# SSD and attention encoder, one core: the sum of squares of y over the head pairs, added by a transfer that GpSimd issues

**Trace summary.** How to read it: one execution, slowest core, us unless ns; L and a number is a source line. 1 busy time by engine, 2 the same in 40 slices (tenths; PEclk the granted TensorE clock), 3 DMA queues, 4 the chain that set the end, 5 groups by cost and what they waited for, 6 DMA issues and landing times.

```text
span 2127.1 us, 30983 instructions
## 1 busy us (share of the span) xinstructions
PE 2083.0 (98%) x12412; PEld 1774.5 (83%) x12412; DVE 1074.4 (51%) x1880; ACT 799.7 (38%) x1943; POOL 883.1 (42%) x676
## 2 busy tenths in 40 slices
PE   8999999999999999999999999999999999999997
PEld 7888887788888888877888887888888888888885
DVE  4104332598898889887602223154333414542446
ACT  4123122465564656653322211143324323432353
POOL 5533332232333332225733332664454445544543
PEclk9999999999999999999999999999999999999998
DMA  5221112466666566566421111322131223122213
GB/s 188 90 71 53 51 50 77 151 153 150 149 154 150 146 154 164 139 163 195 159 68 50 51 50 57 113 65 69 52 96 59 59 61 95 57 60 81 67 51 119
DMA packets 214316, 211.96 MB, mean 100 GB/s; under 512 B 24764, under 2 KB 173532, under 8 KB 214173
## 3 DMA queue, kind: packets, MB, share of 16 engines
q1 hardware_dynamic: 206541, 182.20, 28.3%
q0 software_dynamic: 7632, 27.79, 6.9%
HBM read 168.19 MB, written 12.21 MB: 85 GB/s over the span
## 4 chain that ended last, share of the span: by engine, by line
PE 51%; DVE 3%; issue 1%; ACT 0%; DMA 0%; POOL 0%; DVEq 0%; POOLq 0%
PE bank L246 25%; PE bank L301 9%; PE bank L647 6%; PE bank L2485 2%; PE bank L2513 2%; PE bank L1140 2%; PE bank L2496 2%; PE bank L1166 1%; DVE acc L1013 1%; PE bank L1204 1%; DVE acc L1017 1%; PE bank L520 0%; DVE acc L1007 0%; DMA R<-macc_dram 0%; PE bank L2557 0%
## 5 line engine op out<-in xcount | busy, mean ns | idle before, releaser
L246 PE MATMUL bank<-Hh,Wh 128*128 128x512 f32 (+1 forms) x1936 | 652.8, 343 | 4.8 <-ACT R L1342 1.5
L246 PE MATMUL bank<-Hl,Wh 128*128 128x512 f32 (+1 forms) x1936 | 640.6, 337 | 0.0
L246 PE MATMUL bank<-Hh,Wl 128*128 128x512 f32 (+1 forms) x1936 | 566.4, 336 | 1.2 <-DMA Wl<-Wraw 1.1
L190 POOL TENSOR_SCALAR Wh<-Wraw 128x1024 fp32r<-128x1024 f32 x164 | 176.3, 1075 | 742.2 <-issue 555.9
L246 PEld LDWEIGHTS bank<-Hh,Wh 128*128 128x128 f32 x1936 | 367.0, 190 | 52.9 <-issue 12.7
L193 POOL TENSOR_TENSOR Wl<-Wraw,Wh 128x1024 fp32r<-128x1024 f32 x164 | 404.8, 2468 | 13.7
L246 PEld LDWEIGHTS bank<-Hl,Wh 128*128 128x128 f32 x1936 | 367.3, 190 | 37.0 <-issue 1.7
L246 PEld LDWEIGHTS bank<-Hh,Wl 128*128 128x128 f32 x1936 | 348.3, 190 | 40.0 <-DMA Wl<-Wraw 1.6
L371 DVE TENSOR_TENSOR acc<-bank,acc 128x512 f32<-128x512 f32 x240 | 164.0, 690 | 163.3 <-PE bank L301 150.4
L216 POOL TENSOR_SCALAR Wl<-Wraw 128x1024 fp32r<-128x1024 f32 x53 | 68.4, 1291 | 371.8 <-DMA Wraw<-in_ssd_w_in_dram 107.9
L301 PE MATMUL bank<-Wh,Mh 128*128 128x512 f32 x384 | 151.8, 395 | 6.4 <-DVE acc L371 6.4
(11 more groups left out here) (269 smaller groups left out, 3495.2 us busy)
## 6 DMA issues: line engine op xcount, KB each, us to landing
Wraw<-in_na_w_in_dram SPq DMA_DIRECT2D x80, 512.0 KB, 3.7
Wraw<-in_ssd_w_in_dram SPq DMA_DIRECT2D x57, 512.0 KB, 4.0
Wl<-Wraw POOLq DMA_DIRECT2D x53, 512.0 KB, 4.8
Wraw<-in_w_out_dram SPq DMA_DIRECT2D x48, 512.0 KB, 3.3
R<-acs_dram SPq DMA_DIRECT2D x16, 1536.0 KB, 7.5
Wraw<-in_w_mem_kv_dram SPq DMA_DIRECT2D x32, 512.0 KB, 3.9
R<-gs_dram SPq DMA_DIRECT2D x32, 128.0 KB, 3.5
R<-R SPq DMA_DIRECT2D x32, 128.0 KB, 3.4
```

The costliest lines, as they stand in the source:

```text
L190: pool.tensor_scalar(Wh[:, s, :], Wraw[:, s, :], 1.0, 1.0, ALU.mult, ALU.mult).then_inc(pool_c, 1)
L246: mm = pe.matmul(DB[h.k % 2][:, 0:t1 - t0], w[:, k, :], x[:, k, t0:t1], start=(i == 0), stop=(i == 3 * KC - 1))
```

**Old kernel.**

| | before |
|---|---|
| median of 3 runs | 2127.89 us (2126.92 to 2128.8) |
| the profiled execution, its time | 2128.9 us |
| its span | 2127.1 us |
| TensorE busy (PE) | 2083.0 us, 98% |
| VectorE busy (DVE) | 1074.4 us, 51% |
| ScalarE busy (ACT) | 799.7 us, 38% |
| GpSimd busy (POOL) | 883.1 us, 42% |
| VectorE's addition of squares (L1873) | 14 times, 949 / 952 / 1798 ns (min / median / max), first at 481.6 us, last at 925.8 us |

**Task.**

```python
def ssd_branch(h, ...):
    ...
    y = (y_fwd + y_bwd + d_skip[:, None] * xs).reshape(b, t, BRANCH_WIDTH)   # 2048 columns
    y = rmsnorm(y * jax.nn.silu(z[..., :BRANCH_WIDTH]), norm_g)
    ...

def rmsnorm(x, g):
    y = xf * lax.rsqrt(jnp.mean(xf * xf, axis=-1, keepdims=True) + EPS)
```

**Modification.** VectorE's addition is gone. GpSimd issues, once a step and behind its splitting of the unit with the index `unit_index(n + 1) + 1`, a transfer that adds z (the squares of pair n) to `pre.sq`; it first waits for the squares and for the adding transfer before. The semaphore of the sums counts in 16s now. `unit_index(n)` is `dense_index(n)` plus two for each step m < n with `out_in(m)`; `out_in` holds for m = 2, 4, ..., 14. In step 14 one unit of output weights is loaded, in step 15 another, and two more follow behind the steps.

```diff
             def gpsimd(pool):
                 chain(pool, "pool")
 
-                for _ in range(unit_index(PAIRS) - 4 + 2):
+                def add_squares(n):
+                    pool.wait_ge(sq_done, n + 1)
+                    if n > 1:
+                        pool.wait_ge(sq_summed, 16 * (n - 1))
+                    pool.dma_start(pre.sq, z, accum_op=ALU.add).then_inc(sq_summed, 16)
+
+                behind = {unit_index(n + 1) + 1: n for n in range(1, LAST)}
+                for u in range(4, unit_index(PAIRS) + 2):
                     split_unit_by_dma(pool)
+                    if u in behind:
+                        add_squares(behind[u])
...
                     if n == LAST:
-                        act.wait_ge(sq_summed, n - 1)
+                        act.wait_ge(sq_summed, 16 * (n - 1))
                         take_spans(act, z, ACT.Silu)
...
                         if n > 1:
-                            act.wait_ge(sq_summed, n - 1)
+                            act.wait_ge(sq_summed, 16 * (n - 1))
                         take_spans(act, z, ACT.Silu)
...
                     segment()
-                    if n > 1:
-                        dve.wait_ge(sq_done, n)
-                        if n > 2:
-                            dve.wait_ge(sq_summed, n - 2)
-                        dve.tensor_tensor(pre.sq, pre.sq, z, ALU.add).then_inc(sq_summed, 1)
...
                 def squares():
                     pe.wait_ge(sq_done, PAIRS)
-                    pe.wait_ge(sq_summed, LAST - 1)
+                    pe.wait_ge(sq_summed, 16 * (LAST - 1))
```

**Effect.** New time over old: 1.0053, so slower.

The changed kernel takes 2139.36 us (median of 6, 2138.78 to 2142.26) against 2128.95 us of the kernel before (median of 6): 10.4 us more, a ratio of 1.0053 with a 95% interval of 1.0041 to 1.0064. It is slower by 0.5%, clear of the scatter.

What follows compares the result with a forecast made beforehand. The prediction took TensorE to set the pace, with the late last transfer delaying ScalarE's last z and TensorE's y. It summed 2127.9 + 14.1, with two 0.5 us terms cancelling, to 2142.0 us, range 2137.5 to 2146.

Steps and rivals of the forecast that it cites:

- TensorE sets the pace: SSD steps, 600 to 720 us: TensorE busy 119.70 of 120 us, VectorE 111.30, so removing 14 additions of 0.95 us gains little.
- the gain of all other steps: Steps other than the last: about 0.5 us gained, cancelling the 0.5 us for a low TensorE clock.
- the last transfer is the late one: Last adding transfer: issued behind the phase's last but one unit, landing at 949.3 or 948.4 us; most others have room.
- The size of the wait: ScalarE's last z: must wait for all 14 sums, so it is taken 14.1 us later than 934.32.
- The chain behind it, z, copy, carry, y: Last step: copy of the states, carry (935.84) and TensorE's y (937.68) stand in order behind z; TensorE idles meanwhile.
- Half a us more for a low clock after the idle time: TensorE after its idle time: a longer stretch of low clock, about 0.5 us, cancelled by the other steps' gain.
- The sum: Whole kernel: 2127.9 + 14.1, the two 0.5 us terms cancelling, gives 2142.0 us, 0.66% slower; chance of slower 0.93.
- all fourteen transfers cost time as such: Experiments' rival: DMA load, GpSimd waits or latency of the 14 transfers cost time; over 2135 us; no chance given.
- they slow down the loads of weights: Rival in the experiment without sums: transfers contend with weight loads; at least 0.15% faster, under 2122 us; no chance given.

**Why the time rose by 10.4 us, and what of the prediction held.**

The main cause is one adding transfer out of fourteen. The change hangs the addition of pair 14's squares behind the unit with the index unit_index(15) + 1. That index counts two output units for step 14, which loads one, so the unit is the first that is loaded behind the last step, and GpSimd splits it 19.45 us after pair 14's y is gated, since SyncE releases its load only behind VectorE's work of the last step. ScalarE takes the last z over the squares, must wait for all sums first, and stood idle 15.41 us for it; in its order the copy of the states comes behind z, then VectorE's carry, then TensorE's last y, and TensorE's wait before that y grew from 3.39 to 18.87 us. With that one transfer issued one unit earlier and the other thirteen left alone, the kernel took 2126.59 us instead of 2139.36, 0.1% under the 2129.13 us of the kernel before.

Point by point:

- That TensorE sets the pace, and that taking 14 additions of 0.95 us from VectorE gives back little: held in kind. The prediction put the gain of all other steps at 0.5 us; with the last transfer in time the kernel was 2.5 us faster than before by the medians, 0.6 to 4.3 by the interval (0.9997 to 0.998). This term was too small. 0.2 us of the gain lie in the last step. The rest seems to lie ahead of it: pair 14's y was gated at 921.48 us before, at 918.44 in the changed kernel, at 917.15 in the one where ScalarE copies the states ahead of the late wait, and at 918.82 in one that leaves the sums out, with a granted clock of 1.00 in every 20 us up to there in all four. That is 2.7 to 4.3 us earlier, but it rests on one execution of the kernel before, and which waits became shorter was not shown.
- That the last transfer is the late one, and by which unit: held. It was issued behind the split of the last but one unit, at 940.83 us, and in its trace no engine waited for any of the other thirteen.
- The size of the wait: 14.1 us was predicted, by a z taken at 948.4 us in place of 934.32. From the gate of pair 14's y to the z it was 946.37 - 918.44 = 27.9 us against 934.32 - 921.48 = 12.8 before, 15.1 us more. The split began 0.6 us later than reckoned, by the same gate, and the transfer took 5.5 us where 4.8 were reckoned; against that, the issue began at 940.83, 0.35 us before GpSimd's last operation in front of it had ended.
- The chain behind it, z, copy, carry, y: held. With ScalarE's copy of the states ahead of the late wait, TensorE's y started 16.0 us after the gate instead of 31.3. The late transfer still held z, and the time was 2136.97 us.
- Half a us more for a low clock after the idle time: no row stood behind this term. The granted clock was 0.50 while TensorE idled and 0.64 from 950 to 955 us, but 0.57 from 937 to 941 us before as well, so most of it had been paid already. TensorE's y took 954.82 - 949.74 = 5.1 us after and 942.34 - 937.68 = 4.7 before. That is 0.4 more, but a wait of 0.64 us for VectorE behind it was gone: down to the sum of squares it was 963.59 - 949.74 = 13.9 us after and 951.67 - 937.68 = 14.0 before. In the net nothing was added.
- The sum, 2142.0 us, was 2.6 us over the measured 2139.36. It was a rise of 14.1 us over 2127.89, where 10.4 over 2128.95 were measured. By the medians the late transfer alone costs 2139.36 - 2126.59 = 12.8 us and the rest of the change gives back 2.5. In the two profiled executions, before and after, the spans differ by 10.5 us: 3.0 less up to the gate of pair 14's y, 15.1 more from there to TensorE's y, and 1.6 less behind it. In that last part the kernel before had a granted clock of 0.96 from 2060 to 2120 us, where the changed one had 1.00, which is about 60 x 0.04 = 2.4 us (an estimate).
- Between the changed kernel and the one with the last transfer in time the stretch differs by 15.3 us, the medians by 12.8. The missing 2.5 us are not given back right behind the stretch: at TensorE's wait for ScalarE at 1083.28 us (1072.67 in the other kernel) the two are 16.3 us apart, counted from the gate.

```profile
1083.28 0.39 PE L246 MATMUL bank<-Hh,Wh 128*128 128x256 f32 x1 [0.69 <-ACT R L890]
```

```profile
1072.67 0.38 PE L246 MATMUL bank<-Hh,Wh 128*128 128x256 f32 x1 [0.69 <-ACT R L890]
```

The clock elsewhere fits as their cause. The times with the last transfer in time spread over 6.7 us (2123.55 to 2130.27), with a mean granted clock from 0.998 to 0.993, and the shortest of each kernel are 2138.78 - 2123.55 = 15.2 us apart. What sets that clock was not varied, so it stays open.

Two rivals fell. That all fourteen transfers cost time as such would have kept the kernel with the last one in place above 2135 us. That they slow down the loads of weights would have made the kernel without any sums clearly faster than it: that one took 2125.11 us, 0.07% less, with intervals that overlap (0.9973 to 0.9992 and 0.998 to 0.9997), and with the last addition alone put back on VectorE it was 2126.51 us. TensorE's waits for the low parts of the weights from 390 to 915 us say the same: 5.0 us in all before, 1.4 to 5.8 us in the four kernels with transfers, and 2.6 without sums.

That this one wait on ScalarE held back work that had nothing to do with the sums fits what the Trainium skill says in "PSUM — Partial Sum Buffer", section "Engine vs sequencer instructions": the queues of ScalarE, VectorE and GpSimd are strict FIFO. The trace agrees on two engines. The 15.41 us wait on ScalarE held the copy of states that TensorE had finished at 928.1 us. And GpSimd issued a transfer whose squares had been written at 920.7 us only at 940.83, since it waited 18.86 us for the weights of the unit ahead of it and then split that unit.

**What to carry to other kernels.**

When work is moved into another engine's ordered list, find for each of its items, the last above all, what stands in front of it there and what that waits for: here thirteen were in time, and the fourteenth stood behind a load of weights that was released only late in the same step. An index formula that is exact in the steady steps has to be checked against the trace at the end of the loop, by the releaser that the split's row names. Before work is taken from an engine that is 93% busy, look at whether the one that sets the pace ever waits for it: taking 14 additions, 13 us, from VectorE was worth 2.5 us here, and the kernel that adds nothing at all was only 4.0 us faster. And where single executions spread by several us, compare stretches between two fixed operations, and look at the granted clock ahead of them.

**What the runs showed of the hardware.**

VectorE's gate of y, one operation of 128x768 with two inputs, takes 0.96 us, or up to 2.41 us when it meets one of GpSimd's operations on weights (128x1024, 1.04 or 1.37 us). Two cases, the last gate of the kernel before, and one in the middle of the phase in the kernel with the last transfer in time:

```profile
943.17 1.37 POOL L219 TENSOR_SCALAR Wh<-Wraw 128x1024 fp32r<-128x1024 f32 x1
943.81 1.55 DVE L1950 TENSOR_TENSOR R<-R 128x768 f32<-128x768 f32 x1
```

```profile
761.10 2.40 DVE L1954 TENSOR_TENSOR R<-R 128x768 f32<-128x768 f32 x1
...
761.31 1.37 POOL L219 TENSOR_SCALAR Wh<-Wraw 128x1024 fp32r<-128x1024 f32 x1
```

There are 96 gates in the six traces, sixteen in each. Eighteen began inside such an operation or up to 0.22 us ahead of it. Each of these took longer by the time from its start to the end of GpSimd's operation, less 0.14 or 0.15 us: 1.55 - 0.96 = 0.59 us for 944.54 - 943.81 = 0.73 in the first case, 1.44 for 1.58 in the second. In six cases GpSimd began 0.6 us or more behind the start of the gate, and the gate took its 0.96 us, as did the 72 that met none. GpSimd's operation itself took its usual 1.04 or 1.36 to 1.37 us in all of them. The Trainium skill has this in "SBUF — State Buffer", section "Who interferes with whom": a VectorE instruction with two SBUF inputs contends with a GpSimd instruction that reads SBUF. The traces agree.

This took back part of what VectorE was relieved of. All gates together lost 0.6 us before, 1.9 in the changed kernel, 3.2 with its last transfer in time, and 2.9 without any sums. The adding transfers are therefore not needed for it. By these traces, one of each kernel, more gates meet a split once VectorE no longer adds. In the last step, with the last transfer in time, the gate of pair 14 was hit (1.62 us), and of the 0.87 us that the missing addition gave there 0.2 us were left.

An adding transfer of 384 KB within SBUF took 4.0 us from issue to landing by its median, 3.9 at least and 5.5 where it was waited for, behind the 512 KB one that GpSimd had issued 1.6 us ahead of it. Whether that one is the reason no run shows.
